# Local attention of a hybrid encoder step: both parts of V in one weight load, the sink as a score column

**Profiler page.** One profiled execution on the slowest core, in us unless ns is written; L12 is line 12 of the kernel. 1 busy time (PEld: TensorE's weight loads), 2 busy tenths in 40 slices (PEclk: granted clock), 3 DMA queues, 4 the chain that ended last, 5 costly groups with the idle time before them and its releaser, 6 DMA issues.

```text
span 824.5 us, 15910 instructions
## 1 busy us (share of the span) xinstructions
PE 813.7 (99%) x6154; PEld 798.6 (97%) x6154; DVE 618.9 (75%) x1073; ACT 388.1 (47%) x668; POOL 295.2 (36%) x213
## 2 busy tenths in 40 slices
PE   9999999999999999999999999999999999999996
PEld 7999999999999999999999999999999999999995
DVE  4687876356879999876338988488966889488996
ACT  5657775244667758544342333233332333323532
POOL 2562222225545545344434300651035300552330
PEclk9999999999999999999999999999999999999999
DMA  9653112451112211143313113531134113412203
GB/s 285 240 165 99 52 52 66 153 166 52 53 53 87 65 51 51 51 169 125 103 55 100 52 52 104 153 102 53 51 107 147 51 51 102 147 57 78 75 2 115
DMA packets 68416, 78.16 MB, mean 95 GB/s; under 512 B 2536, under 2 KB 65040, under 8 KB 67984
## 3 DMA queue, kind: packets, MB, share of 16 engines
q1 hardware_dynamic: 68080, 76.92, 28.9%
q10 hardware_dynamic: 288, 0.60, 0.2%
HBM read 70.15 MB, written 8.93 MB: 96 GB/s over the span
## 4 chain that ended last, share of the span: by engine, by line
PE 91%; DVE 6%; issue 1%; ACT 1%; DMA 1%; DVEq 0%; SPq 0%; ACTq 0%
PE pan L1560 59%; PE pan L1775 12%; PE att L1775 11%; PE att L1713 1%; PE att L1686 1%; PE pan L1616 1%; PE att L1703 1%; PE att L1560 1%; DVE xT L1393 1%; DMA x_rows<-in_x_sample 1%; PE att L1855 1%; PE pan L1646 1%; DVE sq_sum L1492 0%; PE att L1742 0%; DVE x_out L1479 0%
## 5 line engine op out<-in xcount | busy, mean ns | idle before, releaser
L473 POOL TENSOR_TENSOR w_lo<-raw,w_hi 128x512 fp32r<-128x512 f32 x160 | 222.8, 1416 | 416.0 <-ACT w_hi L813 178.4
L1560 PE MATMUL pan<-a_hi,w_hi 128*128 128x288 f32 x624 | 134.0, 296 | 0.0
L1560 PE MATMUL pan<-a_lo,w_hi 128*128 128x288 f32 x624 | 133.4, 295 | 0.0
L1560 PE MATMUL pan<-a_hi,w_lo 128*128 128x288 f32 x624 | 132.8, 294 | 0.0
L1560 PE MATMUL pan<-h_lo,w_hi 128*128 128x288 f32 x512 | 109.5, 296 | 0.0
L1560 PE MATMUL pan<-h_hi,w_hi 128*128 128x288 f32 x512 | 109.4, 295 | 0.0
L1560 PE MATMUL pan<-h_hi,w_lo 128*128 128x288 f32 x512 | 108.8, 294 | 0.0
L1560 PEld LDWEIGHTS pan<-a_hi,w_hi 128*128 128x128 f32 x624 | 99.7, 188 | 1.0
L1560 PEld LDWEIGHTS pan<-a_hi,w_lo 128*128 128x128 f32 x624 | 100.0, 188 | 0.0
L1560 PEld LDWEIGHTS pan<-a_lo,w_hi 128*128 128x128 f32 x624 | 99.5, 188 | 0.0
L1775 PE MATMUL pan<-F_hi,w_hi 128*128 128x288 f32 x320 | 95.4, 298 | 0.6 <-DVE xT L1393 0.6
(11 more groups left out here) (279 smaller groups left out, 1750.5 us busy)
## 6 DMA issues: line engine op xcount, KB each, us to landing
raw<-in_w_in SPq DMA_DIRECT2D x34, 512.0 KB, 4.8
raw<-in_w_up SPq DMA_DIRECT2D x32, 512.0 KB, 4.5
raw<-in_w_down SPq DMA_DIRECT2D x32, 512.0 KB, 4.7
raw<-in_w_out SPq DMA_DIRECT2D x8, 512.0 KB, 4.1
x_spill<-xT SPq DMA_DIRECT2D x1, 2304.0 KB, 7.0
xT<-x_spill SPq DMA_DIRECT2D x1, 2304.0 KB, 10.4
x_rows<-in_x_prompt SPq DMA_DIRECT2D x4, 512.0 KB, 6.8
raw<-in_w_pa SPq DMA_DIRECT2D x4, 512.0 KB, 4.4
```

The source lines that it names most:

```text
L473: last = nc.gpsimd.tensor_tensor(w_lo[:, slot, k:k + 4, :], raw[:, rs, k:k + 4, j * P:(j + 1) * P], w_hi[:, slot, k:k + 4, :].bitcast(F32) ...
L1560: got = nc.tensor.matmul(out[:, h, 0:HALF], w, x[:, h * HALF:(h + 1) * HALF], start=first and n == 0, stop=last and n == 2)
```

**Timings so far.**

| What | Value |
|---|---|
| time, median of three (lowest to highest) | 827.5 us (826.42 to 828.25) |
| the profiled execution: its time, its span | 826.33 us, 824.5 us |
| busy TensorE matmul / weight load | 813.7 us (99%) / 798.6 us (97%) |
| busy VectorE / ScalarE / GpSimd | 618.9 us (75%) / 388.1 us (47%) / 295.2 us (36%) |
| granted TensorE clock, mean | 0.998 |

**Reference program.**

```python
def sink_attention(q, k, v, bias, sinks, valid=None):
    s = jnp.einsum('...qngd,...knd->...ngqk', q, k) * (HEAD_DIM ** -0.5) + bias
    if valid is not None:
        s = jnp.where(valid, s, NEG_INF)
    sink = jnp.broadcast_to(sinks.reshape(SWA_KV_HEADS, SWA_GROUP, 1, 1), s.shape[:-1] + (1,))
    p = jax.nn.softmax(jnp.concatenate([s, sink], axis=-1), axis=-1)[..., :-1]
    return jnp.einsum('...ngqk,...knd->...qngd', p, v)
```

**Change tried.** The two parts of V lie side by side in SBUF and are now loaded as one block of 128 columns: rows 0 to 63 of the product are the high part of V, rows 64 to 127 the low part, each by both parts of the probabilities (a product of low by low is now in the sum too). A key block takes two matmuls in place of three. ScalarE copies the lower half out of PSUM (`take_low`), VectorE adds it to the upper half into a float tile, and splits that tile one iteration later (`split_outputs`). The sink is put as column 256 into each score row, so that the exponential of the row and its sum hold it; the separate exponentials of the sink and the addition to the denominator go. The scores are laid at the right end of their row (`sw_own`).

```diff
...
         def sw_cols(t):
 
             return slice(0, WIN + NEW) if t == TT else slice(P, 2 * P) if t == 0 else slice(0, 2 * P)
+
+        def sw_own(t):
+
+            return slice(2 * P - WIN - NEW if t == TT else P if t == 0 else 0, 2 * P)
 
         def sw_first(t):
 
...
             def exps(g):
 
                 t, r = SW_ORDER[g % 5], g % 2
-                w, ks = width(t), sw_cols(t)
-                pair = g // 5
+                w, ks = width(t), slice(sw_own(t).start, 2 * P + 1)
                 act.wait_ge(max_ready, g + 1)
                 for e in range(2):
-                    nc.scalar.activation(s_sw[0:w, r, e, ks], s_sw[0:w, r, e, ks], ACT.Exp, bias=negm[0:w, r, e:e + 1], scale=-1.0,
-                                         accum_out=den[0:w, r, e:e + 1])
-                for e in range(2):
-                    last = nc.scalar.activation(snk[0:w, r, e:e + 1], nsink[0:w, 2 * pair + e:2 * pair + e + 1], ACT.Exp, bias=negm[0:w, r, e:e + 1], scale=-1.0)
+                    last = nc.scalar.activation(s_sw[0:w, r, e, ks], s_sw[0:w, r, e, ks], ACT.Exp, bias=negm[0:w, r, e:e + 1], scale=-1.0,
+                                                accum_out=den[0:w, r, e:e + 1])
                 last.then_inc(exp_ready, 1)
 
             def normalise(g):
 
                 t, r = SW_ORDER[g % 5], g % 2
-                w, ks = width(t), sw_cols(t)
+                w, ks = width(t), sw_own(t)
                 act.wait_ge(rden_ready, g + 1)
                 for e in range(2):
                     last = nc.scalar.activation(s_sw[0:w, r, e, ks], s_sw[0:w, r, e, ks], ACT.Copy, scale=rden[0:w, r, e:e + 1])
...
                     last = nc.scalar.activation(pT_hi[:, r, lo // P:, :].rearrange("p a n -> p (a n)"), att[:, 2, lo:], ACT.Copy)
                 last.then_inc(pT_ready, 1)
 
+
+            def take_low(g):
+
+                w = width(SW_ORDER[g % 5])
+                act.wait_ge(swo_out, g + 1)
+                nc.scalar.activation(va_low[:, :, 0:w], att[HD:P, 3, 0:2 * P].rearrange("p (e n) -> p e n", e=2)[:, :, 0:w], ACT.Copy).then_inc(va_low_out, 1)
 
             exps(0)
             exps(1)
...
                 ended = sw_ended(SW_LEAD + 3 * g, 2)
                 if ended:
                     round_at(ended + 4)
+                take_low(g)
             round_at(18)
             for n in range(19, 21):
                 round_at(n)
...
 
                 pair, t, r = g // 5, SW_ORDER[g % 5], g % 2
                 w, ks, c0 = width(t), sw_cols(t), sw_first(t)
+                own = sw_own(t)
+                nc.vector.tensor_copy(s_sw[0:w, r, :, 2 * P:2 * P + 1], nsink[0:w, 2 * pair:2 * pair + 2].unsqueeze(2))
                 dve.wait_ge(sc_out, g + 1)
                 for e in range(2):
                     last = nc.vector.tensor_tensor_reduce(
-                        out=s_sw[0:w, r, e, ks], in0=att[0:w, r, e * 256 + c0:e * 256 + c0 + ks.stop - ks.start],
+                        out=s_sw[0:w, r, e, own], in0=att[0:w, r, e * 256 + c0:e * 256 + c0 + ks.stop - ks.start],
                         in1=bias[0:w, 2 * pair + e, ks], scale=-1.0, scalar=nsink[0:w, 2 * pair + e:2 * pair + e + 1], op0=ALU.add, op1=ALU.min,
                         accum_out=negm[0:w, r, e:e + 1])
                 last.then_inc(max_ready, 1)
...
 
                 r, w = g % 2, width(SW_ORDER[g % 5])
                 dve.wait_ge(exp_ready, g + 1)
-                nc.vector.tensor_tensor(den[0:w, r, :], den[0:w, r, :], snk[0:w, r, :], ALU.add).then_inc(den_ready, 1)
-                dve.wait_ge(den_ready, g + 1)
                 nc.vector.reciprocal(rden[0:w, r, :], den[0:w, r, :]).then_inc(rden_ready, 1)
 
             def pT_low(g):
...
 
             def outputs(g):
 
+                w = width(SW_ORDER[g % 5])
+                dve.wait_ge(va_low_out, g + 1)
+                for e in range(2):
+                    last = nc.vector.tensor_tensor(oa_f[e * HD:(e + 1) * HD, g % 2, 0:w], att[0:HD, 3, e * P:e * P + w], va_low[:, e, 0:w], ALU.add)
+                last.then_inc(swo_taken, 1)
+
+            def split_outputs(g):
+
                 pair, t = g // 5, SW_ORDER[g % 5]
                 w, c0 = width(t), t * P
-                dve.wait_ge(swo_out, g + 1)
-                for e in range(2):
-                    last = nc.vector.tensor_copy(oa_hi[e * HD:(e + 1) * HD, pair, c0:c0 + w], att[0:HD, 3, e * P:e * P + w])
-                last.then_inc(swo_hi, 1)
+                dve.wait_ge(swo_taken, g + 1)
+                nc.vector.tensor_copy(oa_hi[:, pair, c0:c0 + w], oa_f[:, g % 2, 0:w]).then_inc(swo_hi, 1)
                 dve.wait_ge(swo_hi, g + 1)
-                for e in range(2):
-                    cols = oa_hi[e * HD:(e + 1) * HD, pair, c0:c0 + w]
-                    last = nc.vector.tensor_tensor(oa_lo[e * HD:(e + 1) * HD, pair, c0:c0 + w],
-                                                   att[0:HD, 3, e * P:e * P + w], cols.bitcast(F32), ALU.subtract)
-                last.then_inc(swo_taken, 1)
+                nc.vector.tensor_tensor(oa_lo[:, pair, c0:c0 + w], oa_f[:, g % 2, 0:w], oa_hi[:, pair, c0:c0 + w].bitcast(F32),
+                                        ALU.subtract).then_inc(oa_split, 1)
 
 
             scores(0)
...
                 ended = sw_ended(SW_LEAD + 3 * g, 2)
                 if ended:
                     take_qkv(ended, ended, ended % 2)
+                if g:
+                    split_outputs(g - 1)
                 outputs(g)
+            split_outputs(SW_TILES - 1)
             take_qkv(14, 14, 0)
             nc.vector.memset(vR[NEW:P, TT, :], 0.0)
 
...
 
             def transpose_p(g):
                 t, r = SW_ORDER[g % 5], g % 2
-                w = width(t)
+                w, c0 = width(t), sw_first(t)
                 pe.wait_ge(p_ready, g + 1)
                 if g:
                     pe.wait_ge(pT_split, g)
                 for kb, _, kn in key_blocks(t):
                     for e in range(2):
                         c = (2 * kb + e) * P
-                        got = nc.tensor.transpose(att[0:kn, 2, c:c + w], s_sw[0:w, r, e, kb * P:kb * P + kn], ident[0:w, 0:w])
+                        got = nc.tensor.transpose(att[0:kn, 2, c:c + w], s_sw[0:w, r, e, c0 + kb * P:c0 + kb * P + kn], ident[0:w, 0:w])
                 got.then_inc(pT_out, 1)
 
             def values(g):
...
                 pe.wait_ge(pT_split, g + 1)
                 if g:
                     pe.wait_ge(swo_taken, g)
-                terms = [(*block, *parts) for block in key_blocks(t) for parts in ((0, pT_hi), (0, pT_lo), (1, pT_hi))]
-                for m, (kb, vt, kn, v_part, p_part) in enumerate(terms):
-                    got = nc.tensor.matmul(att[0:HD, 3, 0:256].rearrange("p (e n) -> p e n", e=2)[:, :, 0:width(t)],
-                                           va_st[0:kn, vt, g // 10, v_part, :], p_part[0:kn, r, 2 * kb:2 * kb + 2, 0:width(t)],
+                terms = [(*block, part) for block in key_blocks(t) for part in (pT_hi, pT_lo)]
+                for m, (kb, vt, kn, p_part) in enumerate(terms):
+                    got = nc.tensor.matmul(att[:, 3, 0:256].rearrange("p (e n) -> p e n", e=2)[:, :, 0:width(t)],
+                                           va_st[0:kn, vt, g // 10, :, :].rearrange("p a n -> p (a n)"), p_part[0:kn, r, 2 * kb:2 * kb + 2, 0:width(t)],
                                            start=m == 0, stop=m == len(terms) - 1)
                 got.then_inc(swo_out, 1)
 
```

More of the change, by code:

```diff
@@ L47 @@
 KEYS = SEQ + WIN + NEW
+SWS = 2 * P + 4
 def width(t):
@@ L101, in build @@
         negm = keep("negm", [P, 2, 2])
-        snk = keep("snk", [P, 2, 2])
         den = keep("den", [P, 2, 2])
@@ L135, in build @@
         bias = work("bias", [P, SWH, 2 * P], 62272)
-        s_sw = work("s_sw", [P, 2, 2, 2 * P], 70464)
-        pT_hi = work("pT_hi", [P, 2, 4, P], 74560, F32R)
+        s_sw = work("s_sw", [P, 2, 2, SWS], 70464)
+        pT_hi = work("pT_hi", [P, 2, 4, P], 74624, F32R)
+        oa_f = work("oa_f", [P, 2, P], 78720)
+        va_low = work("va_low", [HD, 2, P], 79744)
         pT_lo = work("pT_lo", [P, 2, 4, P], 34592, F32R)
@@ L197, in build @@
         sw_staged, sc_out, max_ready = sem("sw_staged"), sem("sc_out"), sem("max_ready")
-        exp_ready, den_ready, rden_ready = sem("exp_ready"), sem("den_ready"), sem("rden_ready")
+        exp_ready, rden_ready = sem("exp_ready"), sem("rden_ready")
+        va_low_out, oa_split = sem("va_low_out"), sem("oa_split")
         qa_ready, bias_ready = sem("qa_ready"), sem("bias_ready")
@@ L1834, in v_rows @@
                     rows(VB, V_ORDER[n], V_BANKS[n], vrows_out)
+                if u == 0:
+                    pe.wait_ge(oa_split, SW_TILES)
                 half_panel(18 + 2 * u, 0, slot4(2 * u), oa_hi, oa_lo, middle=None if u else first_v_rows)
```

**Predicted.** The prediction took TensorE to bound the kernel: 2.8 + 1.0 = 3.8 us off its path would give 823.7 us. It expected most of that lost in new waits of the value matmuls: 826.0 us, range 823.3 to 829.8 us.

**Outcome.** The kernel now needs 0.54% more time.

The changed kernel takes 832.07 us (830.77 to 832.49), the kernel before 827.33 us in the same runs: ratio 1.0054, 95% interval 1.0044 to 1.0064, so 3.6 to 5.3 us slower. The profiled execution has a span of 829.2 us.

A forecast was written before the change was run, and what follows sets the result against it.

The forecast's parts named there:

- Shorter value steps, 3.8 us off TensorE: Value matmuls on TensorE: 0.23 us off each of twelve full tiles, about 0.12 us off the other eight, 3.8 us together.
- The loop of ScalarE and VectorE as what takes the gain: Loop repeated per tile: grows some 0.2 us by the fold; with the sink column, 3 to 6 us over 20 tiles.
- About 0.1 us more for the sink column: In the loop between ScalarE and VectorE: the sink column lengthens each tile's round by about 0.1 us.
- The loop had slack in most iterations: Loop between ScalarE and VectorE: its slack keeps new waits of the value matmuls from taking quite all of the 3.8 us.
- The strongest other side: Loop binds in every tile, costs 6 us against 3.8 us saved, ends at about 829.7 us; slower by over 0.2%: 0.28.

**Why the prediction was wrong, and where it was right.**

**The main cause.** The kernel is 4.7 us slower (832.07 against 827.33 us) because two parts of the change meet in one loop. A tile's low part of the probabilities needs the work of ScalarE and VectorE on the tile before it, so these two engines form a loop from tile to tile. The fold of the low half into the output puts ScalarE's copy of the low half and VectorE's two additions, 0.39 + 0.28 + 0.28 us, between the exponentials of one tile and the low part of the next, so that ScalarE and VectorE, not TensorE, set the pace of the tiles; and in that loop now stand VectorE operations within SBUF, the copies of the sink above all, that are held up until GpSimd has ended its own: 0.63 to 1.11 us in place of 0.15 us in five tiles. With GpSimd's work beside the tiles taken away the changed kernel took 826.43 us; with the sink copied for two tiles only, 827.87 us, beside a kernel before of 827.79 us; with the low half left out, 825.77 us. In the changed kernel either load without the other is as good as free, and both together cost the difference. With the sink change alone the kernel took 826.88 us, no other time than the 826.9 us of the kernel before beside it.

**Shorter value steps, 3.8 us off TensorE: right in kind, somewhat too large.** The prediction took four matmuls of 128 loaded columns at the pace of the scores, 0.47 us for a full tile in place of 0.70 us. With the low half and GpSimd's work beside the tiles both left out, the trace shows 0.47 to 0.48 us for the nine of the twelve full tiles in which TensorE binds. For the other eight tiles the prediction took 0.12 us each; the four of the first prompt block gained that (from 0.36 to 0.24 us), the four sample tiles of 64 rows nothing (0.50 us before, 0.54 us there). In that kernel five tiles took 18.63 us in place of 19.41 us, which is 3.1 us over the 20 tiles, and it was 1.7 to 4.1 us faster than the kernel before.

**The loop of ScalarE and VectorE as what takes the gain: right in kind and nearly in size, as far as the fold goes.** The prediction named the loop and its pieces, and gave a growth by the fold of some 0.2 us per tile. In the changed kernel a full tile's round holds the copy of the low half, two additions and the reciprocals, 0.39 + 0.28 + 0.28 + 0.17 us, where the kernel before, in the one stretch in which this loop bound it, had the sink's exponentials and the copy of the probabilities, 0.37 + 0.49 us: 0.26 us more. With GpSimd's work beside the tiles taken away, the loop's own pace was 19.27 us for five tiles, where TensorE alone would take 18.63 us and the kernel before took 19.41 us: 4 times 0.64 us is 2.6 us of waits, and the kernel came out at 826.43 us. That this is close to the 826.0 us that were forecast says nothing for the forecast as a whole: it was for a kernel with GpSimd's work in place.

**"About 0.1 us more for the sink column": the step that failed.** The prediction priced the copy as a small operation on VectorE. It took 0.07 us of the chain of waits where GpSimd was idle, and up to 1.03 us where it was not. In the five tiles in which it was held up it was longer than its usual 0.15 us by 0.48 + 0.76 + 0.76 + 0.96 + 0.96 = 3.9 us, and by 0.99 us in the first tile, before the loop. The prediction left GpSimd out of its sum without a reason. The profile before had the sign of it, an addition of two numbers per row to the denominator beside GpSimd's subtractions:

```profile
81.74 2.52 POOL L473 TENSOR_TENSOR w_lo<-raw,w_hi 128x512 fp32r<-128x512 f32 x2 [7.13 <-ACT w_hi L557]
...
83.41 0.87 DVE L1051 TENSOR_TENSOR den<-den,snk 128x2 f32<-128x2 f32 x1
```

It took 0.87 us where 0.16 us was usual, and ended 0.02 us after GpSimd's operation. By the rule of the Trainium skill, "SBUF — State Buffer", section "Who interferes with whom", a VectorE copy in a two-port mode can contend with GpSimd, and so can an operation with two inputs in SBUF where GpSimd's reads SBUF; other operations with at most one input in SBUF do not. The traces agree: the new splits out of SBUF rose to 1.27 us, the old ones out of PSUM never took over 0.29 us.

**"The loop had slack in most iterations": wrong for the kernel after.** The prediction counted on it to keep part of the gain. The chain of waits of the kernel after stays on ScalarE and VectorE through nearly all of the tiles up to 140 us, so whatever lengthens one of their operations moves the end. In the kernel before there was slack enough: its value steps' weight loads waited 0.5 us in all. Without the removal of the sink's exponentials it would have been worse: with both parts of V in one load and the sink left as it was, the kernel took 837.66 us.

**The strongest other side** was that the loop binds in every tile, costs 6 us against the 3.8 us saved, and ends at 829.7 us. It did bind in nearly every tile, but by itself that ended at 826.43 us, with GpSimd's work beside the tiles taken away; the rest of the way to 832.07 us came by the hold-ups. The sum was not sound either: where another loop binds in every tile, what TensorE saves doesn't come off the time.

**What to carry to other kernels.**

Ahead of moving work from a full engine to others, write down the loop that those others form from one tile to the next, and compare its length with the time of a tile; busy shares of 47% and 75% hid a loop that was nearly as long as a tile. A tiny VectorE copy within SBUF isn't tiny if GpSimd works beside it in long instructions, 1.11 us in place of 0.15 us here: keep it out of the loop. A source in PSUM, out of which the old splits ran unhindered, may serve too; it was not tried for the sink column. A cost that is harmless alone can be the whole loss once another part of the same change has used up the slack, so test the parts apart and together.

**What the runs showed of the hardware that was not expected.**

A copy of 128 rows of two numbers took 0.63 to 1.11 us in five tiles beside GpSimd's subtractions of 128x512, about 1.26 us each, and ended within 0.04 us of one's end. Not every VectorE operation within SBUF was held up: reciprocals of the same two numbers took 0.17 us in the middle of GpSimd's work (at 106.25 us), and the longest of 20 took 0.168 us. The score rows, which take the scores from PSUM and the bias from SBUF, took 0.483 us at most. And the hold-up depends on the moment: with the sink change alone, the copies after the first took 0.40 us at most; that one came 0.91 us after GpSimd's operation had started, where those of 1.11 us came 1.45 and 1.44 us after the start of a pair of them, early in the second.
